# A two-block transformer kernel: matmuls of several first units side by side, norms without GpSimd, and a front norm that follows its modulation panels

## Chip, cores and metric

One core of one Trainium2 chip. The metric is the device time of one execution in microseconds (us). The kernel before takes 1842.12 us (median of three runs, 1841.23 to 1848.15).

## What is computed

Two transformer blocks in float32 follow one another, on 256 tokens of width 1024 and, in the first block, on 256 context tokens beside them. What matters here of the reference, cut to its skeleton:

```python
def first_block(x, c, ctx, c_ctx, ada_w, ada_b, norm1_g, norm2_g, ...):
    for i in range(DEPTH):                      # DEPTH = 2
        mx = (silu(c) @ ada_w[i] + ada_b[i])[:, None, :]
        mc = silu(c_ctx) @ ada_w[i] + ada_b[i]
        sx1, cx1, gx1, sx2, cx2, gx2 = split(mx, 6)      # shift, scale, gate
        ax = rms_norm(hx, norm1_g[i]) * (1 + cx1) + sx1  # and ac for the context
        yx, yc = mixer(ax, ac, w_in, w_out, ...)
        hx = hx + gx1 * yx
        hx = hx + gx2 * mlp(rms_norm(hx, norm2_g[i]) * (1 + cx2) + sx2)
        if i == 0: the same two lines for hc
    return rms_norm(hx, final_g)

def second_block(x, ...):
    for l in range(DEPTH):
        c_q, c_kv, k_r, q_d, k_d, v_d = split(rms_norm(x, attn_norm[l]) @ w_in[l])
        x = x + concat(mla(c_q, c_kv, k_r), dilated_attention(q_d, k_d, v_d)) @ w_out[l]
        x = x + conv_ffn(rms_norm(x, ffn_norm[l]), w_up[l], conv_w[l], conv_b[l], w_down[l])
    return x
```

## The kernel before

**Tiles.** The width of 1024 is eight tiles (KT) of 128 partitions; tokens lie along the free axis, 256 (N) of the sequence and in block one 256 of the context behind them, so a norm there is 512 columns wide ("wide") and later ones are 256 ("narrow"). Every large product is a split product (`split_product`, L2041): weight and activation are each a high part rounded to fp32r and a low part, and per tile three matmuls are issued, high by high, high by low, low by high, all eight tiles into one PSUM bank. A unit of 256 columns and two column halves is 48 matmuls.

**The plan.** `plan()` (L155) writes one list of units (`stat` for a norm, `tok`, `relu2`, `conv` for the products that read a norm, `resid` for the products that add into H, `ada_row` and `ada` for the modulation, `flip` for tables). Every engine walks this one list in its order, and each does its own part of a unit before it goes on to the next. A unit takes PSUM bank u mod 8 (BANKS), where u counts the units that TensorE computes; before a unit TensorE waits until the unit eight before it has been drained (`consumed`), and then until the weights of the unit are ready.

**Weights.** The SyncE queue (L1137) loads them as chunks of 512 KB into six slots (`raw`, RAW = 6); a slot is loaded again when its old chunk has been used. A chunk for a split product goes through two more steps into one of four slots (`parts`, SPLIT = 4): ScalarE copies it to the high part (`high_parts`, L1260, the copy at L1245) and VectorE subtracts for the low part (`low_parts`, L1055, L1062); half of the w_up_2 chunks (`c.pool`) are subtracted on GpSimd instead. The unit at which a chunk is split is fixed in `plan()`: the last unit that used the chunk four before it, and if the next unit in the list is a norm, the split is moved behind it:

```python
        if i >= SPLIT:
            at = max(at, split[i - SPLIT].users[-1])
        ...
        while put_at + 2 < c.users[0] and units[put_at + 1].kind in ("stat", "apply", "prep"):
            put_at += 1
```

Both engines do the splits of a unit after all their other work of this unit (L1570, L2017). The modulation panels (`ada_w`) are used unsplit.

**A norm (`stat`, dst AT).** ScalarE squares the tiles of H (L1277); GpSimd adds tiles 0 to 5 (wide) or 0 to 3 (narrow) into one (L1197); TensorE multiplies that and the remaining tiles with ones (`sums_of`, L2060, two instructions per float32 tile); ScalarE takes Ln and Exp (L1349, L1357); VectorE refines (three operations, L1654 to L1658). Then tile by tile VectorE scales (L1797, 256 columns at a time), ScalarE adds the shift and rounds to the high part (L1369, L1374, L1245), and the low part is made by VectorE for even tiles (L1050) and by GpSimd for odd ones (L1048). There are six such norms: n1 and n2 of layer 0 and n1 of layer 1 (wide), n2 of layer 1 and the two before the convolutional FFN (narrow). The first product unit reads the tiles as they come, with no other unit's matmuls in between.

**The front.** The first sixteen chunks are the shift panels 0 to 3 and then the scale panels 4 to 7 of layer 0, with x and ctx (H) loaded behind the first six. Each panel is 16 matmul instructions (`ada_row`, L2084) and a transposition (`ada`, L2090); the norm n1 comes after all of them, then twelve units `tok` (576 matmuls of 256 columns). The `flip` units "near" lie between the last panels; the six `flip` units "dil" lie between the last `resid` of the first mixer and the norm n2, and VectorE copies them out of PSUM (L1726).

Of the kernel before, what the change touches and what calls it, by code (L numbers as in the profile page):

```python
# [38 lines left out]
P = 128  # L39
D = 1024  # L40
KT = D // P
N = 256
# [112 lines left out]
def plan():  # L155
# [139 lines left out]
    for k, d in enumerate(ada(0, (0, 1))):  # L295
        put(d)
        if k == 8:
            add("dil_row", ("dil_row",))
            add("lam", ("lam",))
        if k >= 10:  # L300
            add("flip", ("flip", "near", k - 10), what="near", i=k - 10)
    norm("n1", 0, 2 * N, "norm1_g", shift=0, scale=1)
    for n in range(6):
        pan = panel("even_w_in", 0, 0, KT, n * PW)
# [46 lines left out]
    for l in range(2):  # L351
# [68 lines left out]
        for g, pairs in enumerate(groups):  # L420
# [9 lines left out]
            if g + 1 < len(groups):  # L430
# [6 lines left out]
                 statn=0, mod_pool=0, sums=0, relu=0, ada_row=0, ada=0)  # L437
# [14 lines left out]
    for pos, x in enumerate(units):  # L452
        if x.kind not in ("post", "tail", "apply", "mix", "soft", "flush", "prep", "rstd", "final"):
            x.u = u
            u += 1
# [9 lines left out]
        if x.kind == "stat":  # L465

            x.mod, x.mod_pool = count["mod"], count["mod_pool"]
            x.no_sum = count["sums"]

            x.summed = 6 if x.width == 2 * N else 4  # L470
            x.square = count["square"]
            x.n = count["statn"]
            count["mod"] += x.kts // 2 if x.dst == "AT" else x.kts
            count["mod_pool"] += x.kts // 2 if x.dst == "AT" else 0
            count["sums"] += x.kts == KT
# [26 lines left out]
    for i, c in enumerate(split):  # L502
# [5 lines left out]
        if loaded > at and before[-1].name != "ada_w":  # L508
# [9 lines left out]
        c.pool = int(c.name == "w_up_2" and c.col_lo == 0)  # L518
# [8 lines left out]
def two_block_kernel(nc, A, out_h):  # L527
# [6 lines left out]
    with ctx:  # L534
# [53 lines left out]
        ANG = sb("ANG", [P, 2, 2, 16])  # L588
        KRD = sb("KRD", [P, 2, 2, 16])
# [5 lines left out]
        QS = sb("QS", [P, 16])  # L595
        LV = sb("LV", [64, 4])
# [27 lines left out]
        sines_ready = sem("sines_ready")  # L624
        pack_in = sem("pack_in")
# [18 lines left out]
        mod_pool_ready = sem("mod_pool_ready")  # L644
# [118 lines left out]
        for x in stats_by_n:  # L763
            if x.dst == "AT":
                x.scaled = total
                total += KT * (x.width // N)
# [256 lines left out]
        def tile_normed(eng, st, kt):  # L1023

            if st.dst != "AT":
                eng.wait_ge(mod_ready, st.mod + kt + 1)
            elif kt % 2:
                eng.wait_ge(mod_pool_ready, st.mod_pool + kt // 2 + 1)
            else:
# [1220 lines left out]
```

## Time and profile before

| what | us |
| --- | --- |
| median of three runs | 1842.12 |
| the profiled execution, its time | 1842.97 |
| its span, first to last instruction | 1841.2 |
| TensorE busy | 1713.1 (93%) |
| VectorE, ScalarE, GpSimd busy | 1061.7, 842.6, 221.5 |

The span is the time from the first to the last instruction in the trace; 1.8 us of the profiled execution lie around it. TensorE's matmuls overlap, so its busy share is the time in which some matmul was in flight, and how fast it gets on is read from the start of one matmul to the start of the next. In timelines a bracket gives how long the engine had been idle before and what ended the wait.

### The profile page before, as it was taken

The page shows a single profiled execution, that of the slowest core. Times are in us where ns is not written, and L with a number is a line of the kernel's source. Part 1 is how long each engine was busy: PE and PEld are TensorE (multiplying, and loading weights), DVE is VectorE, ACT ScalarE, POOL GpSimd, SP SyncE. Part 2 cuts the span into 40 slices and gives each one's busy share as a digit, 9 for nine tenths or more (in the row PEclk, how much of TensorE's full clock was granted, in tenths as well). Part 3 has the DMA queues.
Part 4 walks back from the last instruction along what each step waited for, and adds up shares of the span by engine and source line. Part 5 has one row for each costly group of instructions (what it writes and reads, how often), then busy time and mean ns, then how long its engine had stood idle before and what let it go on. Part 6 is the DMA issues. An engine that isn't in the chain of part 4 may idle for free.

```text
span 1841.2 us, 31203 instructions
## 1 busy us (share of the span) xinstructions
PE 1713.1 (93%) x12144; PEld 1501.3 (82%) x12144; DVE 1061.7 (58%) x1950; ACT 842.6 (46%) x1585; POOL 221.5 (12%) x175
## 2 busy tenths in 40 slices
PE   3799989899999998998689999998999999989998
PEld 1596557688888877995589999967999898689998
DVE  1616654744444435438556666775878657568775
ACT  1427762523232334226444445674645456745443
POOL 3300002100000022210010001002312200033321
PEclk9899999999999998999889999999999999999999
DMA  9425663433333323327346665522666546046663
GB/s 290 137 72 184 217 196 103 118 100 92 103 92 103 91 86 110 115 70 228 101 132 183 182 183 160 155 70 69 184 180 180 145 127 193 20 126 177 180 184 92
DMA packets 406257, 254.50 MB, mean 138 GB/s; under 512 B 8448, under 2 KB 405024, under 8 KB 406112
## 3 DMA queue, kind: packets, MB, share of 16 engines
q1 hardware_dynamic: 404576, 248.80, 46.2%
q0 software_dynamic: 1536, 3.71, 0.8%
q8 instruction: 98, 1.61, 0.4%
q14 instruction: 47, 0.39, 0.1%
HBM read 251.36 MB, written 1.11 MB: 137 GB/s over the span
## 4 chain that ended last, share of the span: by engine, by line
PE 84%; DVE 7%; DMA 3%; ACT 3%; issue 2%; POOL 1%; SPq 0%; DVEq 0%; ACTq 0%; POOLq 0%
PE bank L2049 69%; PE bank L2150 3%; PE bank L2161 2%; PE bank L2084 2%; DMA raw<-ada_w 2%; PE bank L2171 2%; DVE WORK L1797 2%; PE bank L2028 2%; PE bank L2060 1%; DVE parts L1062 1%; PE bank L2177 1%; ACT parts L1245 1%; PE bank L2145 1%; PE bank L2186 1%; PE bank L2090 1%
## 5 line engine op out<-in xcount | busy, mean ns | idle before, releaser
L2049 PE MATMUL bank<-AT,parts 128*128 128x256 f32 (+1 forms) x4704 | 691.8, 309 | 23.4 <-DVE AT L1050 9.7
L2049 PEld LDWEIGHTS bank<-AT,parts 128*128 128x128 f32 x4704 | 640.6, 193 | 73.3 <-issue 25.2
L1062 DVE TENSOR_TENSOR parts<-raw,parts 128x1024 fp32r<-128x1024 f32 (+1 forms) x324 | 443.8, 1395 | 172.8 <-ACT parts L1245 172.3
L1245 ACT ACTIVATE parts<-raw 128x1024 fp32r<-128x1024 f32 (+1 forms) x368 | 368.8, 1041 | 326.1 <-PE bank L2049 315.1
L2049 PE MATMUL bank<-HID,parts 128*128 128x256 f32 (+1 forms) x2592 | 401.2, 317 | 9.1 <-DVE HID L1698 9.1
L2049 PEld LDWEIGHTS bank<-HID,parts 128*128 128x128 f32 x2592 | 368.7, 193 | 39.9 <-DVE HID L1698 9.7
L2049 PE MATMUL bank<-parts,AT 128*128 128x256 f32 x2112 | 269.8, 290 | 20.0 <-DVE AT L1050 13.7
L2049 PEld LDWEIGHTS bank<-parts,AT 128*128 128x128 f32 x2112 | 262.9, 197 | 25.6 <-issue 12.2
L1062 POOL TENSOR_TENSOR parts<-raw,parts 128x1024 fp32r<-128x1024 f32 x44 | 105.9, 2407 | 510.5 <-ACT parts L1245 510.5
L1245 ACT ACTIVATE TOK<-bank 128x512 f32<-128x512 f32 (+2 forms) x160 | 71.3, 487 | 153.2 <-PE bank L2049 127.1
L1930 DVE SCALAR_TENSOR_TENSOR H<-bank,MOD,H 128x256 f32<-128x256 f32 x120 | 52.6, 480 | 152.9 <-PE bank L2049 152.9
L1197 POOL TENSOR_TENSOR WORK<-WORK 128x512 f32<-128x512 f32 (+1 forms) x32 | 44.3, 1385 | 670.1 <-ACT WORK L1277 465.1
L1915 DVE TENSOR_TENSOR PR<-PR 128x512 f32<-128x512 f32 x48 | 33.2, 692 | 120.6 <-ACT PR L1476 120.6
L1476 ACT ACTIVATE PR<-bank 128x512 f32<-128x512 f32 x48 | 28.7, 597 | 156.6 <-PE bank L2049 156.6
L1541 ACT ACTIVATE PR<-bank,PAR 128x256 f32<-128x256 f32 x88 | 44.9, 561 | 111.1 <-PE bank L2049 111.1
L2161 PEld LDWEIGHTS bank<-CON,PR 128*128 128x128 f32 x384 | 44.2, 148 | 59.8 <-issue 56.0
L2161 PE MATMUL bank<-CON,PR 128*128 128x128 f32 x384 | 62.4, 295 | 23.5 <-DVE PR L1876 17.5
L2084 PE MATMUL bank<-raw,CS 128*32 128x256 f32 x768 | 55.1, 412 | 30.5 <-DMA raw<-ada_w 18.4
L1424 ACT ACTIVATE PR<-bank,NM 128x256 f32<-128x256 f32 (+1 forms) x128 | 73.5, 579 | 11.6 <-DVE NM L1691 10.6
L2084 PEld LDWEIGHTS bank<-raw,CS 128*32 128x32 f32 x768 | 22.1, 115 | 52.4 <-issue 44.1
L1988 DVE SCALAR_TENSOR_TENSOR PR<-bank,PAR,PR 128x255 f32<-128x255 f32 x88 | 38.4, 478 | 37.0 <-ACT PR L1541 36.6
L1245 ACT ACTIVATE HID<-PR 128x512 fp32r<-128x512 f32 x70 | 43.6, 624 | 22.5 <-DVE PR L2008 20.6
(195 smaller groups left out, 1341.4 us busy)
## 6 DMA issues: line engine op xcount, KB each, us to landing
raw<-mlp_w SPq DMA_DIRECT2D x128, 512.0 KB, 4.2
raw<-ada_w SPq DMA_DIRECT2D x96, 512.0 KB, 4.7
raw<-w_up SPq DMA_DIRECT2D x88, 512.0 KB, 4.6
raw<-w_in SPq DMA_DIRECT2D x32, 512.0 KB, 4.5
raw<-w_down SPq DMA_DIRECT2D x32, 512.0 KB, 4.5
raw<-odd_w_in SPq DMA_DIRECT2D x24, 512.0 KB, 3.9
raw<-w_out SPq DMA_DIRECT2D x16, 512.0 KB, 4.8
raw<-even_w_in SPq DMA_DIRECT2D x12, 512.0 KB, 5.5
```

The source lines that it names most:

```text
L1062: ng.tensor_tensor(chunk_part(c, 1), chunk_raw(c), chunk_part(c, 0).bitcast(F32), ALU.subtract)\
L1197: ins = nc.gpsimd.tensor_tensor(SQ[:, 0, 0:x.width], SQ[:, 0, 0:x.width], SQ[:, kt, 0:x.width], ALU.add)
L1245: return nc.scalar.activation(o, i, ACT.Copy)
L1424: nc.scalar.activation(PR[:, soft.nm % 4, 0:j["keys"]], b[:, 0:j["keys"]], ACT.Exp, bias=nb, scale=query_root(j) if j["kind"] == "M" else ...
L1541: ins = nc.scalar.activation(o[:, i, :], b[:, i * N:(i + 1) * N], ACT.Identity, bias=par("conv_b", c), scale=par("conv_w", 3 * c + 1))
L1797: ins = V.scalar_tensor_tensor(norm_dst(x, kt, v * N, (v + 1) * N), norm_src(x, kt, x.width)[:, v * N:(v + 1) * N], s, RSTD[:, x.n % 2, v ...
L1930: ins = V.scalar_tensor_tensor(h, b[:, v * N:(v + 1) * N], MOD[:, (1 if x.key[1] == "odd_w_out" else x.layer), x.gate * KT + kt, g:g + 1], ...
L1988: step(V.scalar_tensor_tensor(o[:, i, 1:N], b[:, i * N:i * N + N - 1], par("conv_w", 3 * (c + i)), o[:, i, 1:N], ALU.mult, ALU.add))
L2049: ins = MM(out, stay, move, start=kt == 0 and i == 0, stop=kt == kts - 1 and i == 2)
L2084: last = MM(bank[GW * j:GW * j + GW, x.u % BANKS, 0:PW], CS[:, kt, :], exact(x, kt, 0, PW), start=kt < GROUPS, stop=kt >= KT - GROUPS, til ...
L2150: last = MM(b[:, 0:x.job["keys"]], q, key, start=True, stop=True)
L2161: last = nc.tensor.transpose(b[:, o:o + P], PR[:, s.nm % 4, t * P:(t + 1) * P], ident)
```

## The change

- The norms use GpSimd for the sum of squares alone. VectorE makes all low parts, and all w_up_2 splits (`c.pool = 0`).
- In wide norms with a shift the odd tiles are handled whole: VectorE multiplies 512 columns by the root, ScalarE applies scale and shift in two halves and rounds in one copy.
- After each norm but the first, three first units (wide) or two (narrow) are computed side by side, tile by tile, in place of one after another.
- The ones-products of the norm's earlier tiles are issued inside the last `resid` unit before the norm; one tile (wide) or two (narrow) stay behind it.
- The "dil" flips move behind the norm n2 of layer 0, and ScalarE copies them.
- In the front the panels come as shift 0, scale 4, shift 1, scale 5 and so on. The norm n1 comes after the first pair, with no GpSimd, and is applied two tiles at a time (`apply`) as each scale panel is done; the first two `tok` units are computed two tiles at a time (`ahead`). The first even_w_in panel is loaded after the first four modulation panels, and is split at the second `apply`.
- The first `latent` unit of each layer is computed for six tiles in both halves, then the sums, then the last two tiles.
- Banks whose two halves are filled in turns are opened by one matmul with a zero matrix Z.

The core of the diff:

```diff
+    order = [n for i in range(4) for n in (i, 4 + i)]
+    for k, n in enumerate(order + [None]):
+        if n is not None:
+            add("ada_row", layer=0, n=n, panel=panel("ada_w", 0, 0, KT, n * PW))
+        if k == 3:
+            first = panel("even_w_in", 0, 0, KT, 0)
+        if k:
+            add("ada", ("ada", 0, order[k - 1]), layer=0, n=order[k - 1])
+        if k == 2:
+            norm("n1", 0, 2 * N, "norm1_g", shift=0, scale=1)
+            st = units[-1]
+        if k and order[k - 1] >= 4:
+            add("apply", layer=0, i=order[k - 1] - 4, st=st)
+        if k == 4:
             add("dil_row", ("dil_row",))
             add("lam", ("lam",))
+        if k in (5, 6):
+            for i in range(3 * k - 15, 3 * k - 12):
+                add("flip", ("flip", "near", i), what="near", i=i)
+        if k == 6:
+            add("ahead", i=0, panel=first)
+    for i in range(1, 4):
+        add("ahead", i=i)
...
     project_out("even_w_out", 0, 2, True)
+    norm("n2", 0, 2 * N, "norm2_g", shift=3, scale=4)
     for i in range(6):
         add("flip", ("flip", "dil", i), what="dil", i=i)
-    norm("n2", 0, 2 * N, "norm2_g", shift=3, scale=4)
...
+        if c.name == "even_w_in":
+
+            ahead = [d for d in chunks[:c.n] if d.direct][-1].users[-1]
+            at = max(at, ahead + (4 if c.c0 == 0 else 3))
...
-            c.pool = int(c.name == "w_up_2" and c.col_lo == 0)
+            c.pool = 0
...
# ScalarE
+                elif k == "flip" and x.what == "dil":
+                    filled(act, x.u)
+                    copy(TAB[:, :, :].rearrange("p h u -> p (h u)")[:, x.i * 512:x.i * 512 + 512], b)\
+                        .then_inc(bank_drained[x.u % BANKS], 1)
...
+                    if x.dst == "AT" and x.n:
+                        norm_highs(x, range(KT))
+                elif k == "apply":
+                    norm_highs(x.st, range(2 * x.i, 2 * x.i + 2))
...
# VectorE
+            def norm_tiles(x, tiles):
+
+                parts = x.width // N
+                for kt in tiles:
+                    if x.dst == "AT" and whole(x, kt):
+                        V.tensor_tensor(WORK[:, kt, :], H[:, kt, :], RSTD[:, x.n % 2, :], ALU.mult).then_inc(scaled, 1)
...
+                    if x.dst == "AT" and kt > tiles[0]:
+                        norm_low(x, kt - 1)
+                if x.dst == "AT":
+                    norm_low(x, tiles[-1])
...
# TensorE
+            def side_by_side(x, y, z):
+
+                for i in range(KT + 2):
+                    for of, kt in ((x, i), (y, i), (z, i - 2)):
+                        if kt == 0:
+                            bank_free(of)
+                            weights_ready(of)
+                        if kt == 0 and of.kind == "tok":
+                            open_bank(of)
+                        if 0 <= kt < KT:
+                            for c in columns_of(of):
+                                last = column_product(of, c, kt, of.kind != "tok")
+                            if kt == KT - 1:
+                                last.then_inc(bank_filled, 1)
+
+            def one_and_half(x, y):
+
+                for of in (x, y):
+                    bank_free(of)
+                    weights_ready(of)
+                open_bank(x)
+                for kt in range(KT):
+                    for c in range(2):
+                        last = column_product(x, c, kt, False)
...
+                    if kt % 2:
+                        column_product(y, 0, kt // 2)
...
+                        for tiles in ([range(6), range(6, KT)] if early == 1 else [range(kts)]):
+                            if early == 1 and tiles[0] or early == 2 and c == 1:
+
+                                bank_free(after)
+                                sums_of(after, summed_tiles(after)[:-early])
```

`bank_free` is the wait for the unit eight before, `weights_ready` the wait for the low parts of all chunks of a unit; both were there before, ahead of every unit. `side_by_side` serves wide norms (x, y, z are the first three product units), `one_and_half` narrow ones.

## Rows read from the trace of the kernel before

**Rows 1.** Waits of TensorE: line, releaser, us in total, times, longest
```profile
PE bank L2049 <- DVE AT L1050: 23.4, 12, 6.4
PE bank L2084 <- DMA raw<-ada_w: 18.4, 6, 15.9
...
PE bank L2060 <- POOL WORK L1197: 3.0, 2, 1.5
```
**Rows 2.** Windows: us, PE, PEld, DVE, ACT, POOL busy, PEclk, DMA share, GB/s
```profile
37.00:48.00 11.00, 10.13 (x81) 4.01 (x70) 3.20 (x11) 5.18 (x12) 3.54 (x4) 1.00 1.09 351
...
694.00:705.00 11.00, 6.68 (x21) 4.63 (x20) 9.47 (x17) 8.98 (x21) 6.63 (x8) 0.50 0.31 104
705.00:711.00 6.00, 5.95 (x36) 5.96 (x36) 1.99 (x5) 1.31 (x4) 0.00 (x0) 0.68 0.28 90
...
1280.00:1289.50 9.50, 9.15 (x48) 7.98 (x48) 7.20 (x10) 4.71 (x9) 5.39 (x5) 0.70 0.00 1
```
**Rows 3.** The chain that ended last: start, us, what, number of instructions
```profile
73.51 68.55 PE bank L2049 x555
...
379.77 304.71 PE bank L2049 x1344
...
1313.35 11.75 PE bank L2049 x96
```
**Rows 4.** Timeline of the front: start, us, engine, line, instruction
```profile
42.08 1.07 PE L2084 MATMUL bank<-raw,CS 128*32 128x256 f32 x16
...
48.56 1.07 PE L2084 MATMUL bank<-raw,CS 128*32 128x256 f32 x16 [0.27 <-DMA raw<-ada_w]
```
**Rows 5.** Source line L1137, the weight loads, from issue to landing
```profile
DMA to landing us min/median/max: 2.6/4.3/19.3
```
**Rows 6.** Timeline at n1 of layer 1 (wide)
```profile
684.30 2.92 PE L2060 MATMUL bank<-WORK,ones 128*128 128x512 f32 x6
...
685.41 0.63 ACT L1277 ACTIVATE WORK<-H 128x512 f32<-128x512 f32 x1 [4.72 <-DVE H L1930]
...
689.59 0.69 DVE L1656 TENSOR_TENSOR LNV<-LNV,RSTD 128x512 f32<-128x512 f32 x1
...
691.04 1.67 DVE L1797 SCALAR_TENSOR_TENSOR WORK<-H,GS,RSTD 128x256 f32<-128x256 f32 x4
...
692.38 0.49 ACT L1369 ACTIVATE WORK<-WORK,MOD 128x256 f32<-128x256 f32 x1
...
704.03 1.04 ACT L1245 ACTIVATE parts<-raw 128x1024 fp32r<-128x1024 f32 x1
...
705.05 7.19 PE L2049 MATMUL bank<-parts,AT 128*128 128x256 f32 x44 [0.51 <-POOL AT L1048]
...
710.24 0.89 DVE L1824 TENSOR_TENSOR ROT<-bank,CON 128x128 f32<-128x128 f32 x4 [3.84 <-PE bank L2049]
```
**Rows 7.** Timeline at n2 of layer 0 (wide), flips before it
```profile
314.58 5.32 PE L2100 MATMUL bank<-TOK,CON 128*128 128x512 f32 x12
...
340.27 5.05 PE L2049 MATMUL bank<-AT,parts 128*128 128x512 f32 x21 [0.60 <-POOL AT L1048]
```
**Rows 8.** Timeline at n2 of layer 1 (narrow)
```profile
937.62 0.88 DVE L1797 SCALAR_TENSOR_TENSOR WORK<-H,GS,RSTD 128x256 f32<-128x256 f32 x2
...
945.46 2.36 DVE L1062 TENSOR_TENSOR parts<-raw,parts 128x1024 fp32r<-128x1024 f32 x2 [1.14 <-ACT parts L1245]
...
949.95 0.60 ACT L1476 ACTIVATE PR<-bank 128x512 f32<-128x512 f32 x1 [3.64 <-PE bank L2049]
```
**Rows 9.** Timeline at the first FFN norm (narrow)
```profile
1278.34 0.88 DVE L1797 SCALAR_TENSOR_TENSOR WORK<-H,PAR,RSTD 128x256 f32<-128x256 f32 x2
...
1289.57 2.63 PE L2049 MATMUL bank<-AT,parts 128*128 128x256 f32 x20 [0.42 <-DVE parts L1062]
```
**Rows 10.** Timeline at the second FFN norm (narrow)
```profile
1631.64 0.88 DVE L1797 SCALAR_TENSOR_TENSOR WORK<-H,PAR,RSTD 128x256 f32<-128x256 f32 x2
...
1643.57 1.02 ACT L1541 ACTIVATE PR<-bank,PAR 128x256 f32<-128x256 f32 x2 [3.04 <-PE bank L2049]
```

More of the change, by code:

```diff
@@ L452, in plan @@
     for pos, x in enumerate(units):
-        if x.kind not in ("post", "tail", "apply", "mix", "soft", "flush", "prep", "rstd", "final"):
+        if x.kind not in ("ahead", "post", "tail", "apply", "mix", "soft", "flush", "prep", "rstd", "final"):
             x.u = u
@@ L1105, in two_block_kernel @@
             if x.kind == "stat":
+                x.late_tiles = 0
+                if x.dst == "AT" and units[pos - 1].kind == "resid":
+                    x.late_tiles = 1 if x.width == 2 * N else 2
                 x.squared = (0 if x.src == "H" else x.kts) if x.dst != "RAW" else KT
@@ L1116, in two_block_kernel @@
         first = stats_by_n[0]
-        first.squared = KT
-        early_squares[units.index(index[("flip", "near", 0)])] = (first, range(KT // 2))
-        early_squares[units.index(index[("flip", "near", 2)])] = (first, range(KT // 2, KT))
+        first.squared = 0
         @block.sync
@@ L2039, in exact, with split_product @@
                 return of_chunk(x, chunk_raw, kt, c0, w)
-            def split_product(out, x, kts, c0, w, other, weights_stay, ready):
-                for kt in range(kts):
+            def split_product(out, x, kts, c0, w, other, weights_stay, ready, at=None, opens=True, stops=True):
+                for kt in range(kts) if at is None else at:
                     ready(kt)
@@ new lines, in open_bank, with columns_of @@
+            def open_bank(x):
+                MM(bank[:, x.u % BANKS, :], Z[:, :], chunk_part(x.chunks[0], 0)[:, 0:512], start=True, stop=False)
+            def columns_of(x):
+                return range(1) if x.wide else range(2)
+            def side_by_side(x, y, z):
[11 more added lines that the diff above has]
+                                last.then_inc(bank_filled, 1)
@@ new lines, in _ @@
+            first_of = {}
+            for pos, x in enumerate(units):
+                if x.kind == "stat" and x.dst == "AT":
+                    n = 3 if x.width == 2 * N else 2
+                    users = [y for y in units[pos:] if y.kind in ("tok", "relu2", "conv")][:n if x.n else 2]
+                    first_of[users[0]] = users if x.n else []
+            ahead = [index[("tok", 0, 0, tb)] for tb in (0, 2)]
+            together = {y for users in first_of.values() for y in users} | set(ahead)
@@ new lines, in _, with normed @@
+            for pos, x in enumerate(units):
+                if x.kind == "ahead":
+                    for kt in range(2 * x.i, 2 * x.i + 2):
+                        for of in ahead:
+                            if kt == 0:
+                                bank_free(of)
+                                weights_ready(of)
+                                open_bank(of)
+                            for c in range(2):
+                                last = column_product(of, c, kt, False)
+                            if kt == KT - 1:
+                                last.then_inc(bank_filled, 1)
+                if x.u is None or x.kind == "stat" and x.dst == "RAW":
+                    continue
+                def normed(kt):
+                    tile_normed(pe, x.norm, kt)
+                if x in together:
+                    if first_of.get(x):
+                        (side_by_side if len(first_of[x]) == 3 else one_and_half)(*first_of[x])
+                    continue
+                k = x.kind
+                b = bank[:, x.u % BANKS, :]
+                bank_free(x)
+                weights_ready(x)
```

226 lines of the change are left out of this document (123 added, 103 removed).

## The prediction

> **What bounds the kernel now.** TensorE does (93% busy, table above), so I read first its waits and then the stretches round them. The waits [rows 1] show what the change aims at: the low parts that VectorE makes in the norms (23.4 us), the modulation panels in the front (18.4 us, once 15.9), GpSimd's sum (3.0 us). The windows [rows 2] show that half of a norm's loss is not a wait at all: from 694 to 705 TensorE was granted 0.50 of its clock, 1.2 GHz, after it had stood idle, and it stayed there for some us after work was dense again. The chain [rows 3] gives prices at full clock: 11.75 us for 96 matmuls of 256 columns is 0.122 us each, 304.71 for 1344 of 512 columns 0.227.
>
> I compare the kernels by a **virtual start**: when TensorE would have begun the products behind a norm had it then run at full clock without a stop. Before:
> - front: 555 of 576 matmuls were left at 73.51 and done at 142.06 [rows 3]; 142.06 - 576 x 0.122 = 71.8.
> - n1, layer 1: the first unit's 48 matmuls were drained at 710.24 [rows 6]; less 5.86, 704.4.
> - n2, layer 0: at 340.27 [rows 7] the 21 matmuls of seven tiles were done; less 21 x 0.227, 335.5.
> - n2, layer 1: drained at 949.95 [rows 8], so 944.1.
> - FFN norms: second unit starts at 1289.57 [rows 9], so 1283.7; first unit drained at 1643.57 [rows 10], so 1637.7.
>
> **What the change does there, and what holds it up.** Side by side is only possible if the second unit's weights and the banks are there while the norm runs. I traced both through the plan.
>
> *Weights.* A chunk cannot be split before the last user of the chunk four earlier, which for the fourth chunk behind a norm (narrow: for the third and fourth) is the last `resid`; the plan then moves it behind the norm, where both engines do it after all their norm work. The rows agree: ScalarE splits at 704.03, with the norm over, VectorE at 945.46 (two in 2.36), and the second FFN unit waited 0.42 us for such a split [rows 6, 8, 9]. Before, this hurt little, because only the second unit needs them and the first covers it. In the changed kernel `one_and_half` waits for both units' weights ahead of its first matmul, and `side_by_side` for those of y after one tile of x, so in n1 of layer 1 and the three narrow norms TensorE stands until norm and split are over. In n2 of layer 0 the weights are there, but x takes the bank eight units after the first "dil" flip, which ScalarE now copies after the whole norm.
>
> No row here shows whether a later matmul can pass a waiting one. The Trainium skill (TensorE: Matmul & The Clock Gate, Step-by-step: what each phase is for) says that weight loads are pulled ahead while the matmuls themselves stay in program order; by it the wait holds x too and the sum below stands, without it the first rival's time would.
>
> *The norm itself.* VectorE, wide, per pair of tiles: four operations of 0.42 (1.67 for four) [rows 6] and two of 512 columns at 0.69 and, for the even tile, its two low parts among the four: 3.1 us; four pairs and the lead 13.4, tile 0 after 2.5. ScalarE's pair is 4 x 0.49 + 0.63 = 2.6 [rows 6], so it ends about 0.75 sooner. Narrow: 2 x 0.44 a tile [rows 8], 7.2 us, ScalarE 0.4 sooner. That is within 0.7 us of before: GpSimd's share is taken over because VectorE no longer collides with it.
>
> *The ones-products.* Moved into the last `resid`, they end that unit later by 4 x 0.44 (5.32 for twelve) [rows 7] = 1.7 (wide), or 6 x 0.22 = 1.3 (narrow). Before, they ran while VectorE and ScalarE made the last square, which took 1.74 us from 684.30 [rows 6]; this cover is now idle time. So the norm starts later: by 1.4 at n1 of layer 1 (1.55, less about 0.2 for a table load that goes), by 0.9 at n2 of layer 1; earlier by 0.6 at the FFN norms, where 1.5 of waiting for GpSimd [rows 1] goes, since it no longer splits weights ahead of its sum. At n2 of layer 0 the twelve flip instructions leave the path: resid end 314.58 + 1.72, square 1.74, last tile 0.9, that is 319.0 in place of 322.3; the norm starts 3.3 earlier, at 322.9 (3.82 behind the sums' end, as 687.22 to 691.04 in rows 6).
>
> *Cold clock.* TensorE idles 10 to 13 us and starts at 1.2 GHz. After dense work began at 705.05 half clock lasted (1 - 0.68) x 2 x 6 = 3.8 us, in the FFN norm (1 - 0.70) x 2 x 9.5 = 5.7 [rows 2]: a price of 1.9 to 2.9; I take 2.3, nearer the denser case.
>
> **The sum,** virtual starts after less before:
> - n2, layer 0: ScalarE ends the norm at 322.9 + 12.65, splits a chunk (1.04), copies flip 0 (0.63): TensorE from 337.4; + 2.3 - 335.5 = **+4.2**. The flips' copies cost nothing else: ScalarE waits there.
> - n1, layer 1: norm from 692.4; ScalarE done 705.05, split high 706.1, low 1.2 (half of 2.36) 707.4; TensorE from 707.5, 6 matmuls done (-0.7), three bank openings (+0.7): 709.8 - 704.4 = **+5.4**. Then the third panel, which is split when x is filled: 2 x 1.04 on ScalarE, on VectorE 1.65 of rope (my estimate) and 2.4 of splits, 4.2 in all, where y and z leave 24 x 0.122 = 2.9: **+1.3**.
> - n2, layer 1: norm from 938.5, done 945.7, two splits to 948.5; 948.7 + 0.2 + 2.3 - 944.1 = **+7.1**.
> - First FFN norm: from 1277.75, done 1284.95, splits 1288.0: 1290.6 - 1283.7 = **+6.9**, and 0.6 for the next unit's split (5.3 us behind x, with 39 x 0.122 of cover). Second: the same 353.3 later (1278.34 and 1631.64) [rows 9, 10]: 1643.9 - 1637.7 = **+6.2**, and 0.6.
> - `latent`: sums some 1 us later, less cover gained; no row shows it: 0 to 1.5, **+0.7**.
> - w_up splits on VectorE: 1.2 each, two per unit of 5.86 us, beside 3 to 4 us of its own: hidden; 0, at best -2.5.
> - Front: as the last panel's product began at 48.56, waiting for DMA [rows 4], loads bound it: 512 KB at 351 GB/s [rows 2] is 1.5 us. The 15th chunk (panel 3) reuses the slot of the even_w_in chunk and waits until VectorE has split that, after the second `apply`. That needs panel 2, whose two chunks land where the sixth panel's did, 42.08 [rows 4], since even_w_in took two places: + 1.07, transposition 0.4, VectorE 0.6, 44.2; 3.2 to the end of ScalarE's part, 1.04 and 1.2: issue at 49.9 and 51.1, a us more at half clock. Landing 4.3 later [rows 5], panel 3 at 55.6, panel 7 3 us behind. Then TensorE in order: panel 3 at half clock 1.9, transposition 0.7, six flip instructions 3.8, `ahead` 0 2.9 + 0.5, panel 7 1.1, two transpositions with a copy 1.3, three `ahead` 8.8: 76.6 for 96 matmuls, virtual start 64.9, **-6.9**. The sums of squares lie in the wait for panels [rows 1]. Bounds -10 (full clock) and -4 (sums at half clock, second `apply` late).
>
> By the Trainium skill's fit (DMA: Bandwidth & Descriptors, Anatomy of one DMA: 2.0 us plus bytes over 436 GB/s, given for GpSimd's queue) such a load would take an estimated 3.2 us; with that the front would win 1.1 us more. I keep the row.
>
> Sum: -6.9 + 4.2 + 6.7 + 7.1 + 7.5 + 6.8 + 0.7 = **+26**. The profiled execution took 1842.97, 0.85 above the median, so 1869 there, **1868** as a median.
>
> **Rivals.**
> - *It works as meant:* weights and banks hold nobody up. Then virtual starts are first tile plus cold clock: 327.7 (-7.8), 697.9 (-6.5), 942.7 (-1.4), 1281.6 (-2.1), 1634.9 (-2.8); with the front and `latent` -27, **1815**. It decides if the split of the fourth chunk ends before tile 0 is ready. Against it: 704.03, 945.46 and the wait at 1289.57 [rows 6, 8, 9]. 0.10.
> - *The front wins more:* panels 3 and 7 keep the loads saturated. Then the last product starts 3 us behind 48.56, tile 7 is ready at about 58.6, virtual start 48.4, -23.4 instead of -6.9: **1852**. Against it: the slot's wait. 0.10.
> - *The front wins nothing,* if half clock stretches the sums, `apply` and flips: **1875**. For it: TensorE is idle most of the first 36 us. 0.12.
>
> **The numbers.** Forecast 0.68 at 1868; the low ends of all terms give +13, the high ends +35. The range 1848 to 1880 takes in these, the second and third rival, and leaves out the first and tails. About 0.5% (9 us) is what a measurement can tell from no change: faster 0.10, same 0.10 (mostly the second rival), slower 0.80.
>
> **What would show it.** Right: in each later norm one long TensorE wait of 10 us or more ended by VectorE's `parts` (or, at n2 of layer 0, by ScalarE's TAB copy), half clock behind it; a load gap near 46 to 50 us; `tok` products ending near 135. Wrong: matmuls of two units alternating during a norm, or the first panel of `tok` done before 65.

## The result, and the profile after

The changed kernel takes 1861.39 us (median of four runs, 1861.0 to 1863.91) against 1841.67 for the kernel before in the same comparison: a ratio of 1.0104, 95% interval 1.0088 to 1.0121, **slower by 19.7 us, some 1%**. The prediction was 1868, with 1848 to 1880 as its range. The profiled execution took 1861.27, its span 1859.4 against 1841.2.

First the waits of TensorE in the changed kernel, as in [rows 1] (line, releaser, us in total, times, longest):

```profile
PE bank L2146 <- DVE parts L1081: 47.9, 4, 12.5
...
PE bank L2108 <- ACT WORK L1316: 12.8, 6, 5.2
PE bank L2223 <- DMA raw<-ada_w: 12.4, 6, 5.2
...
PE bank L2097 <- ACT TAB L1262: 10.8, 1, 10.8
```

The 23.4 us of waits for the low parts of tiles are down to 3.7 (one wait, `DVE AT L1069`, below), and GpSimd's 3.0 us are gone. In their place stand four long waits of about 12 us in the line that opens a bank (L2146), released by VectorE's split of *weights*, and one of 10.8 us released by ScalarE's copy of a table. These five are the later norms. The line of ScalarE's squares (L1316) stood at 1.3 us in two waits before: the ones-products that stay behind the last product now wait for the last squares with nothing left to cover the time (5.2 of the 12.8 lies in the front). The timeline at n1 of layer 1 (start, us, engine, line, instruction) is the pattern:

```profile
688.84 0.88 DVE L1709 SCALAR_TENSOR_TENSOR WORK<-H,GS,RSTD 128x256 f32<-128x256 f32 x2
...
691.16 1.02 PE L2097 MATMUL bank<-parts,AT 128*128 128x256 f32 x6 [3.74 <-DVE AT L1069]
...
692.14 0.69 DVE L1067 TENSOR_TENSOR AT<-WORK,AT 128x512 fp32r<-128x512 f32 x1 [0.24 <-ACT AT L1262]
...
701.35 1.04 ACT L1262 ACTIVATE parts<-raw 128x1024 fp32r<-128x1024 f32 x1
702.50 1.23 DVE L1081 TENSOR_TENSOR parts<-raw,parts 128x1024 fp32r<-128x1024 f32 x1 [0.32 <-ACT parts L1262]
703.87 0.77 PE L2146 MATMUL bank<-parts,Z 128*128 128x512 f32 x1 [11.68 <-DVE parts L1081]
...
725.14 3.21 PE L2097 MATMUL bank<-parts,AT 128*128 128x256 f32 x17 [1.76 <-DVE parts L1081]
```

TensorE does the six matmuls of x's first tile and stands 11.68 us, though x's second tile is ready at 692.83 (692.14 + 0.69), until the norm is over and both engines have split the fourth chunk; then it does in one piece what it should have done beside the norm. At 725.14 it waits for the third panel's split. n2 of layer 0 and the first FFN norm, in the same view:

```profile
329.26 2.04 ACT L1262 ACTIVATE TAB<-bank 128x512 f32<-128x512 f32 x4
...
329.89 15.37 PE L2097 MATMUL bank<-AT,parts 128*128 128x512 f32 x59 [10.79 <-ACT TAB L1262]
...
1296.29 1.99 ACT L1262 ACTIVATE parts<-raw 128x1024 fp32r<-128x1024 f32 x2
1297.43 2.36 DVE L1081 TENSOR_TENSOR parts<-raw,parts 128x1024 fp32r<-128x1024 f32 x2 [0.59 <-ACT parts L1262]
...
1299.94 0.77 PE L2146 MATMUL bank<-parts,Z 128*128 128x512 f32 x1 [11.88 <-DVE parts L1081]
```

To see where the time went I take the same VectorE or ScalarE drain in both traces and subtract its start times. One such pair, the first drain of layer 0's mlp, before and after:

```profile
385.30 0.88 DVE L1930 SCALAR_TENSOR_TENSOR H<-bank,MOD,H 128x256 f32<-128x256 f32 x2 [0.91 <-PE bank L2049]
```
```profile
381.39 0.88 DVE L1977 SCALAR_TENSOR_TENSOR H<-bank,MOD,H 128x256 f32<-128x256 f32 x2 [0.91 <-PE bank L2097]
```

That is 3.9 us earlier. A stage's own part is its shift less the shift at the end of the stage ahead of it; the last column holds the terms of my sum.

| stage, up to the drain | before | after | shift | own part | predicted |
| --- | --- | --- | --- | --- | --- |
| front and first attention: first product into H | 276.69 | 269.47 | -7.2 | -7.2 | -6.9 |
| n2, layer 0: first mlp product into H | 385.30 | 381.39 | -3.9 | +3.3 | +4.2 |
| n1, layer 1, and attention: first product into H | 915.35 | 919.29 | +3.9 | +7.8 | +6.7 |
| n2, layer 1: first mlp product into H | 978.86 | 990.42 | +11.6 | +7.6 | +7.1 |
| latent and attention: first product into H | 1254.78 | 1267.11 | +12.3 | +0.8 | +0.7 |
| first FFN norm: third conv unit | 1301.36 | 1320.02 | +18.7 | +6.3 | +7.5 |
| first FFN, next attention: first product into H | 1608.06 | 1623.64 | +15.6 | -3.1 | 0 |
| second FFN norm: third conv unit | 1655.44 | 1677.35 | +21.9 | +6.3 | +6.8 |
| second FFN: end | 1841.18 | 1859.41 | +18.2 | -3.7 | 0 |

Seven terms are within 1.2 us. What is missing from +26 lies almost wholly in two lines where I had put nothing: the FFNs behind their norms, -6.8 us. Each number is the difference of two single profiled executions. Part of a stage is not the change's: the attention behind n1 of layer 1 took 93.3 to 96.0 us in the profiles of the twelve kernels here, and is 1.2 us shorter here than before.

### The profile page after: what moved, and what is told of

The parts are those of the page before. It is cut to its first block, busy times and chain, and to the rows that moved or that the text cites. A ratio compares the mean times of both kernels' runs of the same rounds, so it can differ in the third digit from the quotient of the medians.

```text
span 1859.4 us, 31123 instructions
## 1 busy us (share of the span) xinstructions
PE 1705.9 (92%) x12164; PEld 1498.2 (81%) x12164; DVE 1042.7 (56%) x2004; ACT 842.4 (45%) x1575; POOL 81.6 (4%) x90
## 4 chain that ended last, share of the span: by engine, by line
PE 84%; DVE 8%; ACT 3%; DMA 2%; issue 2%; SPq 1%; DVEq 0%; ACTq 0%
PE bank L2097 69%; PE bank L2293 3%; PE bank L2304 2%; PE bank L2223 2%; DVE parts L1081 2%; DMA raw<-ada_w 2%; PE bank L2314 2%; PE bank L2076 2%; PE bank L2108 1%; SPq L1157 1%; ACT parts L1262 1%; PE bank L2320 1%; PE bank L2288 1%; PE bank L2229 1%; PE bank L2329 1%
## 5 line engine op out<-in xcount | busy, mean ns | idle before, releaser
L2097 PE MATMUL bank<-AT,parts 128*128 128x256 f32 (+1 forms) x4704 | 680.8, 307 | 13.7 <-ACT TAB L1262 10.8
L1081 DVE TENSOR_TENSOR parts<-raw,parts 128x1024 fp32r<-128x1024 f32 (+1 forms) x368 | 434.3, 1213 | 140.8 <-ACT parts L1262 140.7
L2097 PE MATMUL bank<-parts,AT 128*128 128x256 f32 x2112 | 261.8, 286 | 5.5 <-DVE AT L1069 3.7
L2097 PEld LDWEIGHTS bank<-parts,AT 128*128 128x128 f32 x2112 | 258.8, 194 | 6.7 <-DVE AT L1069 4.1
L1217 POOL TENSOR_TENSOR WORK<-WORK 128x512 f32<-128x512 f32 (+1 forms) x27 | 39.4, 1459 | 1186.4 <-ACT WORK L1316 764.6
L2304 PE MATMUL bank<-CON,PR 128*128 128x128 f32 x384 | 62.0, 294 | 21.6 <-DVE PR L1923 15.6
L1455 ACT ACTIVATE PR<-bank,NM 128x256 f32<-128x256 f32 (+1 forms) x128 | 73.4, 579 | 12.3 <-DVE NM L1752 11.4
L1970 DVE TENSOR_TENSOR H<-bank,H 128x512 f32<-128x512 f32 x32 | 22.1, 690 | 60.5 <-PE bank L2097 60.5
```

The lines of the kernel that those rows point to most:

```text
L1081: ng.tensor_tensor(chunk_part(c, 1), chunk_raw(c), chunk_part(c, 0).bitcast(F32), ALU.subtract)\
L1217: ins = nc.gpsimd.tensor_tensor(SQ[:, 0, 0:x.width], SQ[:, 0, 0:x.width], SQ[:, kt, 0:x.width], ALU.add)
L1455: nc.scalar.activation(PR[:, soft.nm % 4, 0:j["keys"]], b[:, 0:j["keys"]], ACT.Exp, bias=nb, scale=query_root(j) if j["kind"] == "M" else ...
L2097: ins = MM(out, stay, move, start=opens and kt == 0 and i == 0, stop=kt == kts - 1 and i == 2 and stops)
L2304: last = nc.tensor.transpose(b[:, o:o + P], PR[:, s.nm % 4, t * P:(t + 1) * P], ident)
```

## Experiments

Each run's stages, as in the table above (own part against before, us), stand together here; the sections below refer to them. FFN means from the third conv unit on; FFN 1 has the attention behind it, n1 the attention of layer 1.

| kernel | front | n2, l. 0 | n1, l. 1 | n2, l. 1 | latent | FFN norm 1 | FFN 1 | FFN norm 2 | FFN 2 | median |
| --- | --- | --- | --- | --- | --- | --- | --- | --- | --- | --- |
| after | -7.2 | +3.3 | +7.8 | +7.6 | +0.8 | +6.3 | -3.1 | +6.3 | -3.7 | 1861.4 |
| weights in the norm | -7.5 | +3.1 | -2.2 | +0.8 | +0.9 | -0.4 | -4.4 | -1.4 | -2.4 | 1828.6 |
| tables early | -8.6 | -9.2 | +9.8 | +7.8 | +1.3 | +6.2 | -3.3 | +6.4 | -3.7 | 1849.9 |
| one after another | -6.6 | +3.5 | +0.5 | -0.4 | +0.6 | -1.1 | -3.6 | -2.1 | -2.9 | 1830.5 |
| before, no GpSimd splits | +2.3 | 0.0 | -0.6 | +0.2 | -0.1 | -2.1 | -5.6 | -2.5 | -2.9 | 1831.1 |
| both holds gone | -5.7 | -9.2 | -5.3 | +0.1 | +0.8 | +0.7 | -2.9 | -1.4 | -2.4 | 1816.0 |
| wide norms only | -6.6 | -9.2 | -6.2 | -0.4 | +2.0 | -1.7 | -3.3 | -2.5 | -3.7 | 1811.8 |
| and front split early | -12.9 | -9.3 | -6.4 | -0.4 | +1.8 | -1.7 | -3.4 | -2.5 | -3.7 | 1803.5 |
| after, sums behind | -5.4 | +1.2 | +3.9 | +5.4 | +0.8 | +5.1 | -3.0 | +4.1 | -2.5 | 1852.8 |
| all mended | -15.6 | -11.1 | -8.7 | -1.8 | +0.9 | -3.1 | -3.2 | -3.5 | -3.0 | 1797.4 |
| all mended, one after another | -15.3 | -5.6 | -1.0 | -1.8 | +0.7 | -2.9 | -2.7 | -3.5 | -3.0 | 1809.5 |

The theory is that of the prediction: side by side is held up by y's weights (four norms) and by the bank of the first dil flip (n2 of layer 0). The rival: the long waits only name the last of many things, and an idle engine's half clock and slower norms are the loss.

### Weights split inside the norm

```diff
 # ScalarE, stat: between the squares and Ln
+                    if x.dst == "AT":
+                        high_parts(x)
                     filled(act, x.u)
...
 # VectorE, stat: ahead of the refinement
+                    if x.dst == "AT":
+                        low_parts(dve, V, x, 0)
...
 # VectorE, behind the unit, and the same for high_parts on ScalarE
-                if k != "conv" or last_hidden(pos):
+                if (k != "conv" or last_hidden(pos)) and not (k == "stat" and x.dst == "AT"):
                     low_parts(dve, V, x, 0)
```

> The changed kernel, but inside a norm both engines split the weights before the root is taken (ScalarE between the squares and Ln, VectorE ahead of the refinement), not behind the norm. Theory W (y's weights hold TensorE up): the four waits of 11.7 to 12.5 us on low parts of weights fall to some 5 to 7 us and end with the first tile; virtual starts come earlier by 12 at n1 of layer 1, 7 at n2 of layer 1, 7 at each FFN norm; together 1828 us (1820 to 1838). Rival C (the loss is the idle engine's half clock and a norm that VectorE makes more slowly): another wait of the same length stands in their place, the later norm start adds 1 us in each, 1861 to 1866.

Measured: 1828.55 us, 32.8 below the changed kernel; against before 0.994 (0.9919 to 0.996). TensorE at n1 of layer 1:

```profile
690.70 1.65 PE L2101 MATMUL bank<-parts,AT 128*128 128x256 f32 x6 [3.74 <-DVE AT L1069]
...
692.58 5.12 PE L2101 MATMUL bank<-parts,AT 128*128 128x256 f32 x30
...
697.77 13.12 PE L2101 MATMUL bank<-parts,AT 128*128 128x256 f32 x108
...
712.68 2.62 PE L2101 MATMUL bank<-parts,AT 128*128 128x256 f32 x11 [1.79 <-DVE parts L1081]
```

The 3.74 us until the first tile (VectorE's AT) are there as in the changed kernel, the 11.68 behind them are gone, and the matmuls of three units run beside the norm. Where the splits stood was the cause in all four norms. The wait for the third panel (1.79) stays, and in the three narrow norms TensorE still waits up to 2.6 us for the splits themselves, which now stand ahead of the norm.

### Tables copied early

```diff
 # ScalarE, stat of n2, layer 0: between Exp and the tiles
+                    if units[pos + 1].kind == "flip":
+                        for y in units[pos + 1:pos + 4]:
+                            table(y)
```

`table` copies a bank out of PSUM and so frees it; the other three flips are copied behind the norm, as in the changed kernel.

> The changed kernel, but ScalarE copies the first three dil flips between Exp and the tiles of the norm n2 of layer 0 (three copies of 0.63 us beside VectorE's refinement); the other three stay behind the norm. Theory B (x waits for the bank of flip 0): the wait of 10.8 us at n2 of layer 0 falls below 6, the virtual start there comes 8 to 11 earlier, 1852 us. Rival T (the tiles come too slowly to feed three units, and clock and last tiles set the end): gain of at most 3, 1858 to 1861.

Measured: 1849.91 us, 11.5 below the changed kernel. The stage n2 of layer 0 goes from +3.3 to -9.2. Its timeline:

```profile
312.00 1.06 ACT L1262 ACTIVATE TAB<-bank 128x512 f32<-128x512 f32 x2
313.32 0.60 ACT L1262 ACTIVATE TAB<-bank 128x512 f32<-128x512 f32 x1 [0.25 <-PE bank L2247]
...
317.65 27.73 PE L2105 MATMUL bank<-AT,parts 128*128 128x512 f32 x121
```

TensorE runs from 317.65 without a wait long enough to be listed, where it started at 329.89. The bank was the hold, and without it the stage gains more than the 7.8 us that my rival had given it. Moving three copies was enough.

### First units one after another

```diff
-                    first_of[users[0]] = users if x.n else []
+                    first_of[users[0]] = []
```

> The changed kernel with the first units behind each later norm computed one after another, as before; all else stays. Theory W: x no longer waits for y's weights and starts with the first tile; virtual starts are those of the kernel before plus the later norm start (1.4 at n1 of layer 1, 0.9 at n2 of layer 1, -0.6 at the FFN norms), so 7.6, 6.7, 6.9 and 6.9 us come back: 1833 us (1828 to 1838). At n2 of layer 0 x still waits for the bank of flip 0: no change there. Rival C (norms without GpSimd are slower, or half clock eats it): the waits stay over 8 us in sum per norm and the time is within 6 of 1861.

Measured: 1830.47 us, 30.9 below the changed kernel, ratio to before 0.9942 (0.9926 to 0.9957). At n2 of layer 1 the wait is for a tile, and short:

```profile
938.10 12.06 PE L2097 MATMUL bank<-AT,parts 128*128 128x256 f32 x75 [4.18 <-DVE AT L1069]
```

The stages fall to +0.5, -0.4, -1.1 and -2.1, and n2 of layer 0 stays at +3.5, both as expected. Together with the run on the weights this closes the case against the rival: with the same norms and no wait for y the loss is gone in all four.

### The kernel before, without GpSimd's splits

```diff
-            c.pool = int(c.name == "w_up_2" and c.col_lo == 0)
+            c.pool = 0
```

> The kernel before, with VectorE in GpSimd's place for the low parts of the w_up_2 chunks, nothing else. The traces show that the distance between the drains of two conv units alternated 5.76 and 6.13 us before and is 5.76 in nearly all after, 16 times. Theory P (the GpSimd splits were late by 0.37 us in each pair): 5.5 to 6 us faster, 1836 us. My prediction's step (VectorE's splits hidden, nothing gained; at best -2.5): 1839 to 1842.

Measured: 1831.06 us against 1840.76, ratio 0.9947 (0.9935 to 0.996): 9.7 us faster, more than either expectation. The source line of VectorE's splits in the first FFN (number, then ns min/median/max), before, with GpSimd's beside it:

```profile
L1062 DVE TENSOR_TENSOR parts<-raw,parts x38: 947/2574/2595, 1292.2 to 1457.7; 128x1024 fp32r<-128x1024 f32 x36, 128x768 fp32r<-128x768 f32 x2
L1062 POOL TENSOR_TENSOR parts<-raw,parts x20: 2399/2408/2418, 1291.3 to 1450.1; 128x1024 fp32r<-128x1024 f32 x20
```

and in this run:

```profile
L1062 DVE TENSOR_TENSOR parts<-raw,parts x60: 950/1218/1226, 1292.2 to 1463.0; 128x1024 fp32r<-128x1024 f32 x56, 128x768 fp32r<-128x768 f32 x4
```

The same instruction takes VectorE 1.22 us alone and 2.57 while GpSimd splits. One pair of before in the timeline:

```profile
1309.61 2.40 POOL L1062 TENSOR_TENSOR parts<-raw,parts 128x1024 fp32r<-128x1024 f32 x1 [3.72 <-ACT parts L1245]
1310.51 2.58 DVE L1062 TENSOR_TENSOR parts<-raw,parts 128x1024 fp32r<-128x1024 f32 x1 [0.18 <-ACT parts L1245]
```

GpSimd ends at 1312.01, VectorE 1.08 later at 1313.09, about its own 1.22 behind the other's end. The unit behind this split starts at 1313.35 in [rows 3]. Two such splits on VectorE alone take 2.35 us together; from GpSimd's start to VectorE's end it was 3.48. The Trainium skill (SBUF — State Buffer, Who interferes with whom) states the rule: a VectorE instruction with two SBUF inputs contends with a GpSimd instruction that reads SBUF, and the one that comes second waits for the other to end. These rows agree with it.

By stages the gain is 2.1 and 2.5 in the FFN norms and 5.6 and 2.9 behind them (2.0 of the 5.6 lies in the attention between, where the other runs have at most 1.0). The front of this profile was 2.3 us late by itself.

The drains of the conv units (ScalarE's L1541) say how much of this is the splits. Before, they start at 1301.36, 1307.49, 1313.25 and 1319.38, so every second distance is 6.13 us in place of 5.76 (in a part of the second FFN it is 5.91 and 5.97 in turn); in this run all are 5.76 but those with other work between. From the third unit to the last that is 3.0 us in the first FFN and 2.7 in the second, and 0.65 and 0.35 ahead of the third unit. The norms start 1.5 us earlier each, since GpSimd no longer splits ahead of its sum: their first operation stands 4.76 us behind the last product into H (1278.57 - 1273.81 and 1624.14 - 1619.38) against 6.3 before (1278.34 - 1272.05). Together this is 9.8, against 9.7 between the medians.

### Both holds gone, and then the narrow norms one after another

The first kernel has the two edits on weights and tables together. In the second the splits stand inside the norm for wide norms only (`x.width == 2 * N` in both conditions), and

```diff
-                    first_of[users[0]] = users if x.n else []
+                    first_of[users[0]] = users if x.n and n == 3 else []
```

> The changed kernel with both holds taken away, the weights split inside every later norm and the first three dil flips copied ahead of the tiles. Theory W and B together: what the two runs alone gave back adds up, 32.8 and 11.5 us, since they lie in different norms: 1861.4 - 44.3 = 1817 us (1813 to 1822). My rival 'it works as meant' had 1815 for this. Rival D (an earlier start of one norm only runs into the next wait): 1822 to 1829.

> As the run with both holds taken away, but the narrow norms compute their first two units one after another, with the splits behind the norm as in the changed kernel; side by side is left for the wide norms alone. If side by side is worth nothing where a norm is narrow (the drains of the two earlier runs put the narrow stages 1.3, 0.7 and 0.7 us in favour of one after another): 2 to 3 us below that run, 1814 us. If it is worth its weights being early: 5 us or more above that run.

Measured: 1816.0 (ratio 0.9852, 0.9834 to 0.9871) and 1811.76 (0.9832, 0.9817 to 0.9848). The two gains add up, and the kernel that works as it was meant to lands 1 us from the 1815 of my first rival. That is luck: the five norms stand 15.1 us better than before where the rival had 20.6, and the 5.3 us of the FFNs, which it had at nothing, make up for it. The second run is 4.2 us below the first, more than the 2 to 3 expected. In narrow norms side by side is worth nothing: their stages are 0.5, 2.4 and 1.1 us better one after another, where the splits stay behind the norm and the first unit covers them.

### The first even_w_in panel split earlier

This stands on the last kernel, with side by side in the wide norms only.

```diff
-            at = max(at, ahead + (4 if c.c0 == 0 else 3))
+            at = max(at, ahead + (0 if c.c0 == 0 else 3))
```

> As the kernel with side by side in the wide norms only, but the first even_w_in panel is split after the first apply, ahead of the second, four units earlier. Theory L (the last panels' loads wait for the slots of that panel): its chunks had landed at 36.5 and 38.1 us, the split ends about 6 us earlier, the last modulation panels land 5 to 6 us earlier, and the first turn starts near 129 in place of 134: 5 us (4 to 7) below that kernel. Rival E (the engines' work and half clock set the front's end): the landing moves but the turns do not, within 1.5 us.

Measured: 1803.49 us, 8.3 below the kernel without this edit, more than the 4 to 7 expected; 6.8 between the two profiled spans, 6.3 of them in the front. The changed kernel's front:

```profile
48.79 2.36 DVE L1081 TENSOR_TENSOR parts<-raw,parts 128x1024 fp32r<-128x1024 f32 x2 [0.32 <-ACT parts L1262]
...
57.23 1.94 PE L2223 MATMUL bank<-raw,CS 128*32 128x256 f32 x16 [5.19 <-DMA raw<-ada_w]
```

and with the edit:

```profile
41.35 2.36 DVE L1081 TENSOR_TENSOR parts<-raw,parts 128x1024 fp32r<-128x1024 f32 x2 [0.60 <-ACT parts L1262]
...
52.87 1.07 PE L2235 MATMUL bank<-raw,CS 128*32 128x256 f32 x16
```

The split moves by 7.4 us, and the panel's product no longer waits for DMA. In the chain that ended last the long piece of `tok` products starts earlier too: 68.39 without the edit, here

```profile
62.23 66.24 PE bank L2109 x552
```

So the slot limited the front, as the prediction's term had it. My second rival, "the front wins more", gets a part of what it had from this: the front stands 12.9 us ahead of before, where the rival had 23.4.

### The ones-products behind the resid

```diff
-                    x.late_tiles = 1 if x.width == 2 * N else 2
+                    x.late_tiles = 0
```

> The changed kernel with all ones-products of a norm behind the last resid, as before. Theory: moved into the resid they delay its end by 1.72 (wide) and 1.3 us (narrow) and save nothing, since they had run beside the last square: 1.4 us back at n1 of layer 1 and at n2 of layer 0, 0.9 to 1.3 at each narrow norm, together 5 to 7: 1855 us. Rival: fewer products behind the square start the norm earlier, and without them it is 2 to 4 us slower: 1864.

Measured: 1852.82 us, 8.6 below the changed kernel, more than the 5 to 7 expected. The five stages gain 2.1, 3.9, 2.2, 1.2 and 2.2, together 11.7; the front of this profile, which the edit does not touch, is 1.8 later, and the second FFN 1.2. At n1 of layer 1 the norm's first operation stands 6.43 us behind the drain of the last product into H:

```profile
680.25 0.88 DVE L1977 SCALAR_TENSOR_TENSOR H<-bank,MOD,H 128x256 f32<-128x256 f32 x2 [3.00 <-PE bank L2097]
...
686.68 0.88 DVE L1709 SCALAR_TENSOR_TENSOR WORK<-H,GS,RSTD 128x256 f32<-128x256 f32 x2
```

In the changed kernel that is 688.84 - 682.35 = 6.49: the move shortened nothing behind the square and cost its whole length ahead of it, 1.75 us in a wide norm (from the mlp's first drain into H to its last it takes 300.96 us in the changed kernel and 299.21 here) and 1.29 in a narrow one. The other 2 us of this stage are TensorE's clock, for the most part: 1.0 at the start of dense work, and 1.5 behind the third panel's wait (last section). Windows of the changed kernel (us, PE, PEld, DVE, ACT, POOL, PEclk), in which dense work began at 703.87:

```profile
702.00:705.00 3.00, 1.13 (x4) 1.07 (x5) 1.40 (x2) 0.94 (x3) 0.00 (x0) 0.50 0.03 8
705.00:708.00 3.00, 3.00 (x16) 3.00 (x15) 0.00 (x0) 0.00 (x0) 0.00 (x0) 0.50 0.52 167
708.00:710.00 2.00, 2.00 (x15) 2.00 (x14) 0.00 (x0) 0.00 (x0) 0.00 (x0) 0.74 0.00 0
```

and of this run, in which it began at 701.71:

```profile
702.00:705.00 3.00, 3.00 (x15) 2.91 (x15) 0.00 (x0) 0.00 (x0) 0.00 (x0) 0.52 0.57 175
705.00:708.00 3.00, 3.00 (x27) 2.96 (x26) 0.00 (x0) 0.00 (x0) 0.00 (x0) 1.00 0.03 5
```

### All mended, and the same without side by side

The kernel with the early front split and, in it, `late_tiles = 0` as just now; and that kernel with

```diff
-                    first_of[users[0]] = users if x.n and n == 3 else []
+                    first_of[users[0]] = []
```

> The kernel with side by side in the wide norms only and the early split of the first even_w_in panel, and in it all ones-products of a norm behind the last resid, as in the run that moved them back alone. If the moved products cost the start of each norm whatever follows it, what came back there, 8.6 us in the medians, comes back here too but for the part that was TensorE's clock: 5 to 8 us below 1803.5, so 1797 us (1794 to 1799), some 2.4% below the kernel before. Rival: side by side takes up an earlier norm start only in part, since the tiles come at VectorE's pace: 1800 to 1804.

> The best kernel so far (1797.4 us) with the first units of the wide norms, too, computed one after another. Two things are read from it. What side by side is worth by itself where nothing holds it: in the best kernel the stages n2 of layer 0 and n1 of layer 1 stand 11.1 and 8.7 us better than before by their drains; if it is side by side that does it, some 7.5 us of each go, 1812 us (1809 to 1816); if the earlier weights, tables and norm start did it, the time stays below 1802. And what the norms without GpSimd cost by themselves: nothing but they and the earlier splits then differs from the kernel before in the stage n1 of layer 1, so by my prediction (within 0.7 us) that stage stands between -2 and +0.7 against before, the attention's -1.2 in it; if VectorE's added work costs, 2 us or more above before.

Measured: 1797.44 us, ratio 0.9765 (0.9748 to 0.9783), **44 us faster than before and 64 than the change as it was**; and 1809.49, ratio 0.9824 (0.9808 to 0.984). Side by side by itself is worth 12 us by the medians. By stages it is 5.5 at n2 of layer 0 and 7.7 at n1 of layer 1, where I had expected 7.5 in each; 1.3 of the 7.7 lies in the attention behind (93.26 us against 94.58), so 6.3 are its own. Without it TensorE waits for every tile, as in this timeline of n1, and falls to half clock meanwhile (granted clock 0.50 from 674 to 687 us; three matmuls take 0.59 at first and then 1.01):

```profile
672.42 0.59 PE L2109 MATMUL bank<-parts,AT 128*128 128x256 f32 x3 [4.27 <-DVE AT L1069]
674.05 1.01 PE L2109 MATMUL bank<-parts,AT 128*128 128x256 f32 x3 [1.04 <-DVE AT L1067]
675.44 1.01 PE L2109 MATMUL bank<-parts,AT 128*128 128x256 f32 x3 [0.38 <-DVE AT L1069]
```

And norms without GpSimd cost nothing: that stage is at -1.0, of which the attention is only -0.2 here. From the drain of the last product into H to the first drain of a `tok` unit (VectorE's first write of ROT, 710.24 in [rows 6]) it takes 24.96 us against 25.73 before. In the changed kernel the attention was -1.2 (+5.1 at the first transposition, 820.07 to 825.21, +3.9 behind the attention).

## Why the prediction was right, and where its sum was wrong

**Sign and mechanism held.** The long waits stand where the prediction put them, with the releasers that it named: four by weights, one by the TAB copy. The runs on weights, tables and order each take away one hold and give back what its terms say. x did not pass y's wait: only its first six matmuls ran, with later tiles ready (the second at 692.83, and nothing ran until 703.87). The `tok` products ended at 134.34, near the 135 that was to show the front. "It works as meant" did not come about because its condition was not met; with the condition met the time was near its 1815, by two errors that cancel (run with both holds gone).

**The term that failed** is "w_up splits on VectorE: 1.2 each ... hidden; 0, at best -2.5". The price was right for VectorE alone, and taken where GpSimd was idle [rows 8]; what I did not price is what the kernel before paid, 2.57 us for VectorE's split beside GpSimd's. Between the drains of the conv units, from the third on, that is 3.0 us in the first FFN and 2.7 in the second, in the changed kernel as in the run that changes nothing else. The other 1.1 of the 6.8 lies in the attention (-0.8) and the last products of each FFN (+0.7 and -1.0), and I have not traced it. I had written that VectorE "no longer collides" with GpSimd in the norms, and forgot it in the splits a few lines on. With -6.8 there the sum is +19, against 19.7 between the medians and 18.2 between the profiled spans.

**FFN norms** came out at +6.3 and +6.3 (predicted +7.5 and +6.8): the 1.5 for GpSimd's wait was right, as the run without its splits shows. Three other terms were off. From the norm's first operation to TensorE's start it took 9.45 us (1290.49 to 1299.94), where the sum had 10.5; the ones-products delayed the norm by 1.29, where it had 0.9; and half clock cost 1.5 at the first and 2.4 at the second, where it had 2.3 (below).

**Ones-products:** right in mechanism, small in size. I had 1.4 at n1 and 0.9 for narrow norms; they cost their whole length, 1.75 and 1.29. The remainder of the 11.7 us that the five stages got back is TensorE's clock, 1.5 behind the third panel's wait and 3.2 at the five starts (two paragraphs below).

**n1 of layer 1** was +7.8 for +6.7: the third panel's wait was 1.76 (1.3 predicted), and behind it came 1.5 us of half clock that I had not counted (last section); up to the attention the stage was +9.0, and that it looks near the term is luck, since the attention gave 1.2 back.

**Cold clock:** 2.3 us taken, bounds 1.9 to 2.9. How long half clock lasted behind TensorE's start can be read from windows of the changed kernel (us, PE, PEld, DVE, ACT, POOL, PEclk):

```profile
333.00:335.00 2.00, 2.00 (x9) 1.59 (x8) 1.37 (x8) 1.47 (x4) 0.00 (x0) 0.86 0.40 117
...
958.00:960.00 2.00, 2.00 (x18) 2.00 (x18) 0.00 (x0) 0.00 (x0) 0.00 (x0) 0.95 0.00 0
...
1302.00:1305.00 3.00, 3.00 (x23) 3.00 (x23) 0.00 (x0) 0.00 (x0) 0.00 (x0) 0.84 0.52 155
...
1660.00:1663.00 3.00, 3.00 (x23) 3.00 (x21) 0.00 (x0) 0.00 (x0) 0.00 (x0) 0.78 0.08 24
```

Ahead of them the granted clock was 0.50. A stretch of length w with a mean granted clock c has 2 (1 - c) w of half clock, so half clock ended at 333.6, 958.2, 1303.0 and 1661.3, and at n1 by the windows above at 709.0; TensorE had started at 329.89, 952.90, 1299.94, 1656.46 and 703.87. Half of each such time is lost: 1.8, 2.7, 1.5, 2.4 and 2.6, together 11.0. In the run with the sums behind the same five starts, after the same 10.8 to 12.5 us of idle time, cost 1.4 to 1.7 each (at n1 from 701.71 to 704.9, 1.6), together 7.8. So 2.3 is a fair middle value, the bounds were too narrow below, and the price varies with more than the length of the idle time.

**Front:** -6.9 predicted, -5.4 to -8.6 in the seven kernels that share it, and its cause, the slot, is shown. The split ended at 51.16 as in the sum (51.1); the load behind it took 5.91 us in the chain that ended last, where the sum had the row's 4.3.

**n2 of layer 0:** +4.2 predicted, +3.3 measured. TensorE started at 329.89; with the 7.2 us of the front that is 337.1, where the sum had 337.4, and half clock cost 1.8 for 2.3. That is nearly all of the difference.

## What to carry to other kernels

When several units are merged into one order, list for each what must be there before its first instruction (weights, bank) and where on its engine that is released; a wait that one unit used to cover for the next becomes everybody's. Take an instruction's duration from a row with the same neighbours as in the stage in question: VectorE's split had two prices in the kernel before, 1.2 us alone (two in 2.36, [rows 8]) and 2.57 beside GpSimd's. Work moved into a covered stretch is only a gain if it was not covered where it stood.

## What was unexpected of the hardware

A short stall can cost TensorE's clock. In the changed kernel the wait of 1.76 us that ended at 725.14 was followed by half clock, though the engine had been dense and at full clock before it:

```profile
723.00:726.00 3.00, 1.24 (x11) 1.06 (x10) 3.00 (x8) 2.55 (x4) 2.48 (x2) 1.00 0.51 160
726.00:729.00 3.00, 3.00 (x16) 3.00 (x16) 3.00 (x4) 0.00 (x0) 2.58 (x2) 0.52 0.75 208
729.00:732.00 3.00, 3.00 (x25) 3.00 (x25) 0.15 (x1) 0.00 (x0) 0.74 (x1) 0.92 0.82 250
```

The next 96 matmuls took 13.23 us, and 13.26 in the run with the weights in the norm. In the run with the sums behind and in the best kernel the same wait, also 1.76 us, left the clock alone, and the 96 took 11.74. The best kernel:

```profile
685.00:688.00 3.00, 1.24 (x11) 1.06 (x10) 3.00 (x5) 2.19 (x5) 3.00 (x2) 1.00 0.31 92
688.00:691.00 3.00, 3.00 (x27) 3.00 (x27) 3.00 (x6) 0.58 (x1) 2.06 (x3) 1.00 0.81 255
```

The same stall cost 1.8 us or 3.3. Eight of these kernels have it, 1.76 to 1.80 us long; the clock fell in three (the changed kernel, weights in the norm, tables early), and nothing in these rows tells beforehand in which.

The front's own time varies too: seven kernels with the same front stood 5.4 to 8.6 us ahead of the one profile of before, so a difference of 2 us there between two single profiles says nothing. The three kernels with the early split of the first panel share a front, too, and stand 12.9, 15.6 and 15.3 ahead.
